# Hybrid encoder step: two input-projection units and the first convolution placed among the preceding tiles, and another order of the mixer's tail

**Profiler page.** One profiled execution on the slowest core, in us unless ns is written; L12 is line 12 of the kernel. 1 busy time (PEld: TensorE's weight loads), 2 busy tenths in 40 slices (PEclk: granted clock), 3 DMA queues, 4 the chain that ended last, 5 costly groups with the idle time before them and its releaser, 6 DMA issues.

```text
span 485.2 us, 7157 instructions; the slowest of 8 cores (478.4 to 485.2 us)
## 1 busy us (share of the span) xinstructions
PE 439.9 (91%) x2722; PEld 370.9 (76%) x2722; DVE 340.9 (70%) x620; ACT 223.4 (46%) x433; POOL 69.0 (14%) x91
## 2 busy tenths in 40 slices
PE   2999899999997958779969878999999999999997
PEld 1778787665655534435759868999999999999997
DVE  3964785684999899952256877978888888843530
ACT  3583244323127624254374455655566665633320
POOL 3899600000021130000001330000000000000000
PEclk9999999999899977959558989999999999999999
DMA  8954932132125000000003465555555555565640
GB/s 211 315 121 105 313 119 91 43 130 87 44 86 188 12 1 0 0 1 3 0 1 107 155 238 174 189 180 175 174 176 187 186 184 170 154 187 172 188 122 23
DMA packets 20475, 60.83 MB, mean 125 GB/s; under 512 B 3240, under 2 KB 6088, under 8 KB 20312
## 3 DMA queue, kind: packets, MB, share of 16 engines
q1 hardware_dynamic: 20440, 60.36, 39.4%
HBM read 58.42 MB, written 1.98 MB: 124 GB/s over the span
## 4 chain that ended last, share of the span: by engine, by line
PE 63%; DVE 20%; DMA 8%; ACT 3%; issue 3%; SPq 3%; DVEq 0%; ACTq 0%
PE bank L234 14%; PE bank L236 14%; PE bank L235 14%; PE bank L1456 7%; DMA pre_raw<-in_x_pre 5%; PE bank L1513 4%; DVE s_v L1229 3%; DVE s_t L958 3%; DMA bias_by_distance<-rel 3%; PE bank L1620 2%; DVE sig L997 2%; DVE x_gain L1394 1%; DVE minus L1056 1%; PE bank L1579 1%; PE bank L1569 1%
## 5 line engine op out<-in xcount | busy, mean ns | idle before, releaser
L1513 PE MATMUL bank<-w_c,pre_raw 128*128 128x256 f32 x224 | 54.2, 398 | 10.7 <-DVE w_c L972 9.5
L1456 PE MATMUL bank<-x_own,w_raw 128*128 128x320 f32 (+3 forms) x192 | 60.7, 474 | 0.0
L1513 PEld LDWEIGHTS bank<-w_c,pre_raw 128*128 128x128 f32 x224 | 43.9, 200 | 18.3 <-issue 12.4
L234 PE MATMUL bank<-xf_hi,w_hi 128*128 128x264 f32 (+1 forms) x184 | 53.6, 291 | 3.6 <-DVE xf_lo L1379 3.1
L236 PE MATMUL bank<-xf_hi,w_lo 128*128 128x264 f32 (+1 forms) x192 | 55.2, 288 | 0.0
L235 PE MATMUL bank<-xf_lo,w_hi 128*128 128x264 f32 (+1 forms) x184 | 52.9, 288 | 0.0
L1456 PEld LDWEIGHTS bank<-x_own,w_raw 128*128 128x128 f32 x192 | 36.7, 195 | 20.8 <-issue 8.1
L234 PE MATMUL bank<-xf_hi,w_hi_more 128*128 128x262 f32 (+1 forms) x168 | 47.8, 284 | 1.4 <-DVE w_lo L966 1.4
L235 PE MATMUL bank<-xf_lo,w_hi_more 128*128 128x262 f32 (+1 forms) x168 | 47.7, 284 | 0.0
L236 PE MATMUL bank<-xf_hi,w_lo_more 128*128 128x264 f32 (+1 forms) x160 | 45.5, 284 | 0.0
L580 POOL TENSOR_TENSOR w_lo<-w_raw,w_hi 128x1024 fp32r<-128x1024 f32 x7 | 17.5, 2494 | 174.9 <-ACT w_hi L673 174.9
(11 more groups left out here) (285 smaller groups left out, 1105.0 us busy)
## 6 DMA issues: line engine op xcount, KB each, us to landing
w_raw<-in_w_gu SPq DMA_DIRECT2D x24, 512.0 KB, 3.4
w_raw_more<-in_w_gu SPq DMA_DIRECT2D x20, 512.0 KB, 3.3
pre_raw<-in_x_pre SPq DMA_DIRECT2D x14, 512.0 KB, 11.2
w_raw<-in_w_z SPq DMA_DIRECT2D x12, 512.0 KB, 3.4
w_raw<-in_w_o SPq DMA_DIRECT2D x8, 512.0 KB, 3.3
w_raw_more<-in_w_dn SPq DMA_DIRECT2D x8, 512.0 KB, 3.7
w_raw<-in_w_dn SPq DMA_DIRECT2D x8, 512.0 KB, 3.8
x_own<-in_x_own SPq DMA_DIRECT2D x4, 480.0 KB, 13.4
```

The source lines that it names most:

```text
L234: pe.matmul(out, s_hi, m_hi, start=first, stop=False)
L1456: ins = pe.matmul(b[:, 0:n], raw[raw_slot(u)][:, c], x_own[:, k, at:at + n], start=(k == 0), stop=(k == KD - 1))
L1513: pe.matmul(b[:, 0:D_CONV], pre_raw[j % PRE_RAW][:, k, :], wc[:, k, :], start=(k == 0), stop=(k == KD - 1))
```

**Starting point.**

- time, median of 3: 487.09 us
- the profiled execution, its own time: 486.97 us
- span of the slowest core in it: 485.2 us (cores 478.4 to 485.2)
- busy: TensorE (PE): 439.9 us, 91%
- busy: VectorE (DVE): 340.9 us, 70%
- busy: ScalarE (ACT): 223.4 us, 46%
- PE busy, 60 to 120 us / 160 to 180 / 200 to 210: 59.4 of 60 / 13.7 of 20 / 4.5 of 10
- DVE busy, 80 to 120 us / 160 to 210: 25.7 of 40 / 49.1 of 50
- granted TensorE clock, 60 to 120 / 210 to 220 / 230 to 240 / 240 to 260: 1.00 / 0.50 / 0.52 / 0.56
- one sum over a preceding tile on DVE (L1041): 1938 ns, 14 of them

**Reference program.**

```python
z = rmsnorm(x, norm_mix) @ w_in
za, zg, zq, zk, zv, zc = split(z)
a = za * sigmoid(zg)                               # conv group, 256 channels
a, conv_new = causal_dwconv(a, conv_past, w, b)    # 31 taps
o_a = silu(layernorm(a, g, b))
q, k = rmsnorm(zq), rmsnorm(zk)                    # per head, 8 and 2 heads of 64
o_b = banded_window_attention(q, k, zv, ...)       # own chunk of 64 and the 2 before
h = scan(a_bar, b_bar * zc)                        # SSM, state 64, 16 groups
y = Re(c_mat h) + d * zc;  zz = gelu(y)
o_c = zz * sigmoid(zz @ w_glu + b_glu)
x = x + concat(rmsnorm(o_a), rmsnorm(o_b), rmsnorm(o_c)) @ w_out
h = rmsnorm(x, norm_ffn)
x = x + (silu(dwconv3(h @ w_gate)) * (h @ w_up)) @ w_down
```

**Modification.**

`g0` and `a0` become the first two units and are computed after the preceding tile 10 (`AFTER_TILE`), with 3 tiles still to come. On VectorE the gating and the first 9 taps of the first convolution stand between and behind the sums of tiles 11 to 13, taps 9 to 19 ahead of `r_sums`, the rest ahead of, behind and after the first half of the SSM. Of the units that stay, the SSM products over the preceding tiles (`r`) follow `c0` and no longer `c1`, and the `bu` products follow `k` and `g1`, no longer `a0` and `q0`. In the attention loop the second half of the SSM and its output come one step earlier or more; `gelu`, the gates' products, the layer norm's root and row, and the gates' sigmoids come ahead of the sums of squares of the attention outputs and the `silu`.

```diff
-Z_UNITS = ("c0", "c1", "k", "g0", "g1", "a0", "q0", "q1", "q2", "q3", "v", "a1")
+Z_UNITS = ("g0", "a0", "c0", "c1", "k", "g1", "q0", "q1", "q2", "q3", "v", "a1")
+AMONG, AFTER_TILE = 2, 10
-BU_AFTER = {"a0": range(4), "q0": range(4, 8)}
+BU_AFTER = {"k": range(4), "g1": range(4, 8)}
...
# ScalarE: among the tiles, and the tail
+            if j == AFTER_TILE + 2:
+                z_out(0)
...
-            if u == Z["c1"]:
+            if u == Z["c0"]:
                 for p in range(PAIRS):
                     sums_out(p)
...
             if i == STEPS:
                 act.wait_ge(*emptied("sum_a", 0))
                 for t in range(2):
                     group_square(hsq[t], omix[:, t, :], D_CONV)
-            if i == STEPS + 1:
                 for t in range(2):
                     gelu(t)
-
+            if i == STEPS + 1:
+                group_root(0)
+
+        for o in range(2):
+            take(gl[o][:], slot(("glu", o))[:, 0:S_N], ("glu", o), ACT.Sigmoid, bias=S["b_glu"][:, o:o + 1])
         act.wait_ge(s_picked, 6)
         for m in range(QT):
             group_square(qz[m], omix[:, 2 + m, :], NHQ * HD)
-        for g in range(2):
-            group_root(g)
-        for o in range(2):
-            take(gl[o][:], slot(("glu", o))[:, 0:S_N], ("glu", o), ACT.Sigmoid, bias=S["b_glu"][:, o:o + 1])
...
+        group_root(1)
         mixed_hi(*MIXED[:4])
...
# VectorE: tiles, units, attention loop, tail
-            if j >= 6:
-                own_normed(j - 6)
-
+            if 6 <= j < 10:
+                own_normed(2 * j - 12)
+                own_normed(2 * j - 11)
+            if j == 11:
+                gated(0)
+                conv(0, 3)
+            elif j == 12:
+                conv(3, 6)
+
+        conv(6, 9)
...
         dve.wait_ge(s_us, 1 + ACT_TILES)
+        conv(9, 20)
         r_sums(0)
         r_sums(1)
         first_state()
-        gated(0)
-        conv(0, 8)
+        conv(20, 24)
         s5_turned_back(0)
-        conv(8, 10)
         s5_scan(0, 0)
         s5_scan(0, 1)
         s5_turned_on(0)
-        conv(10, 16)
+        s5_last(0)
+        conv(24, 28)
         head_inverse()
-        s5_last(0)
-        conv(16, 19)
         gated(1)
...
-            if i < 4:
-                conv(19 + 3 * i, 22 + 3 * i)
+            if i == 0:
+                conv(28, CONV_W)
         group_inverse(0)
+        for t in range(2):
+            scaled(t, 0, s_ln, S["ln_g"][:, t:t + 1])
         dve.wait_ge(s_o, STEPS)
         for k in range(2, 6):
             pick(k)
-        group_inverse(1)
-        for t in range(2):
-            scaled(t, 0, s_ln, S["ln_g"][:, t:t + 1])
-        for k in range(2, 6):
-            scaled(k, 1, s_mixed, S["heads"][:, k:k + 1])
         for o in range(2):
             dve.wait_ge(*emptied("glu", o))
...
+        group_inverse(1)
+        for k in range(2, 6):
+            scaled(k, 1, s_mixed, S["heads"][:, k:k + 1])
...
# TensorE
+            if j == AFTER_TILE:
+                for u in range(AMONG):
+                    z(u)
...
-            if i == STEPS:
+            if i == STEPS - 2:
                 state_output(1)
             if i == STEPS + 1:
                 group_sum(0, hsq, 2)
-
-        for o in range(2):
-            gates(o)
+                for o in range(2):
+                    gates(o)
+
+        group_row(0)
         group_sum(1, qz, 6)
-        for g in range(2):
-            group_row(g)
+        group_row(1)
         group_sum(2, hsq, 8)
         group_sum(3, uT, 10)
```

More of the change, by code:

```diff
@@ L186, in slot_order @@
         o.append(("pre", j))
+        if j == AFTER_TILE:
+            o += [("z", u) for u in range(AMONG)]
         o += {1: [("rel", 0)], 3: [("bt", 0)]}.get(j, [])
@@ L189, in slot_order @@
     for u, name in enumerate(Z_UNITS):
-        o.append(("z", u))
-        if name == "c1":
+        if u >= AMONG:
+            o.append(("z", u))
+        if name == "c0":
             o += [("r", p) for p in range(PAIRS)]
@@ L198, in slot_order @@
     o += [("y", 0)] + [("bu", 8 + i) for i in range(8)]
-    o += [("conv", 0), ("sum_a", 0), ("y", 1), ("sum_a2", 0), ("glu", 0), ("glu", 1), ("sum_b", 0), ("sum_silu", 0), ("sum_c", 0)]
+    o += [("conv", 0), ("y", 1), ("sum_a", 0), ("sum_a2", 0), ("glu", 0), ("glu", 1), ("sum_b", 0), ("sum_silu", 0), ("sum_c", 0)]
     return o
 SLOTS = 3
-BU_AFTER = {"a0": range(4), "q0": range(4, 8)}
+BU_AFTER = {"k": range(4), "g1": range(4, 8)}
 ORDER = {use: n for n, use in enumerate(slot_order())}
@@ L835, in _ @@
             pre_scaled(j)
-        for u in range(NZ):
+        for u in range(AMONG, NZ):
             if Z_UNITS[u][0] != "a":
@@ L1281, in _ @@
         dve.wait_ge(s_us, 1 + ACT_TILES)
-        lo(4)
+        conv(9, 20)
         r_sums(0)
-        lo(5)
         r_sums(1)
         first_state()
-        lo(6)
-        gated(0)
-        lo(7)
-        conv(0, 8)
-        lo(8)
+        conv(20, 24)
         s5_turned_back(0)
-        conv(8, 10)
-        lo(9)
         s5_scan(0, 0)
-        lo(10)
         s5_scan(0, 1)
         s5_turned_on(0)
-        lo(11)
-        conv(10, 16)
+        s5_last(0)
+        conv(24, 28)
         head_inverse()
-        s5_last(0)
-        conv(16, 19)
         gated(1)
@@ L1321, in _ @@
             elif i == 1:
-                lo(13)
-            elif i == 2:
                 for part in range(2):
                     s5_scan(1, part)
+            elif i == 2:
+                s5_turned_on(1)
             elif i == 3:
-                s5_turned_on(1)
+                lo(13)
             elif i == 4:
@@ L1339, in _ @@
             elif i == STEPS - 1:
+                s5_last(1)
+                y_out(1)
                 dve.wait_ge(*filled("sum_a", 0))
@@ L1345, in _ @@
                 ins.then_inc(*empty("sum_a", 0))
-            elif i == STEPS:
-                s5_last(1)
-                y_out(1)
-            if i < 4:
-                conv(19 + 3 * i, 22 + 3 * i)
+            if i == 0:
+                conv(28, CONV_W)
         group_inverse(0)
+        for t in range(2):
+            scaled(t, 0, s_ln, S["ln_g"][:, t:t + 1])
         dve.wait_ge(s_o, STEPS)
@@ L1791, in lay_out @@
     va, vg, vq, vk, vv, vc = (w_in[:, cut[i]:cut[i + 1]] for i in range(6))
-    w_z = units(np.concatenate([vc, vk, vg, va[:, :P], head_rows(vq.T).T, vv, va[:, P:]], axis=1))
+    w_z = units(np.concatenate([vg[:, :P], va[:, :P], vc, vk, vg[:, P:], head_rows(vq.T).T, vv, va[:, P:]], axis=1))
     wo = a["w_out"][0]
```

**Effect.** Run time went up by 3.6%.

The changed kernel takes 506.05 us against 487.85 us, both medians of 6 executions: ratio 1.036, 95% interval 1.032 to 1.041, 18 us slower. The comparisons leave executions out in which some cores show a lower clock than the kernel otherwise gets; here a low clock is part of the result, since every execution of the changed kernel has it on six to eight cores. The profiled execution took 505.12 us.

The account below looks back on a forecast made before the run. TensorE was taken to bound the stretch through the units, VectorE the attention loop, a chain over all engines the tail. +11 -5 -5 gave about +1 us, hence 488 us, range 480 to 495.

Parts of the forecast that it names:

- The late h0 makes TensorE stand some 10 us: Units before attention: h0 at about 120 instead of 107.9 us, bu products asked at about 109; units end some 11 later.
- Nine taps fewer shorten the attention loop by 5 us: Attention loop, bound by VectorE: 12 taps become 3, at 0.58 us each, about 5 us less.
- The tail gives 5 us: Tail: TensorE idles 6.4 us before the convolution group's sums; with sigmoids and silu earlier, about 5 us go.
- The clock costs 2 us, after the stall only: TensorE after the h0 stall: the clock may fall, 2 us more, counted within the +11.

Follow-up runs that it names:

- new tail alone: Kernel before with only the new order of second SSM half, gelu, gates, norms and sums in attention loop and tail: 497.97 us, 0.996 at usual clock.

**Why the prediction was wrong.**

The forecast was 488 us, range 480 to 495, as the sum of +11 us up to attention, -5 us in the attention loop and -5 us in the tail. Measured were 506.05 us, 18.2 us more than before. The main cause is TensorE's clock: granted at 0.81 from about 92 us to about 250 us in the profile, and low on six to eight of the eight cores in every execution, it costs 12.6 us, where the forecast had 2. The other 5.6 us are the new order. The two parts were told apart by running the changed kernel, instruction for instruction, with zeros for the weights of the input projection: it keeps the usual clock on all cores and took 493.43 us, inside the range. Within the changed kernel itself, cores at the low clock took 501.5 us on average and cores at the usual one 489.2. The price of the order is TensorE's wait for h0, the SSM state formed from the preceding tiles: without that wait, cores at the usual clock need 480.9 us, against 489.2 with it and 482.0 before.

The terms one by one, from the timelines of one profile of each kernel (us from the start: first scores of attention, first sum of squares of the convolution group, with which the tail begins, first product of w_out):

| | first scores | first sum | w_out |
|---|---|---|---|
| before, slowest core | 159.2 | 227.4 | 254.1 |
| changed, zero weights, slowest core | 168.9 | 232.6 | 260.2 |
| changed, slowest core | 176.7 | 243.0 | 271.3 |
| before, mean of 8 cores | 158.6 | 225.8 | 250.4 |
| new tail alone, mean of 8 cores | 157.9 | 222.6 | 249.5 |
| changed, zero weights, mean of 8 cores | 168.1 | 231.1 | 257.8 |

- **The late h0 makes TensorE stand some 10 us: right.** The forecast had the first instruction behind the preceding tiles (a reciprocal) at 88 us, the sums that form h0 at 101 and h0 at 120; the trace has 86.8, 99.7 and 118.7. On a core at full clock TensorE stood 8.9 us, and the unit g1 behind it took 7.4 us at half clock instead of 4.5. The first scores come 9.7 us later (forecast 11). With the SSM inputs one unit later and eleven taps moved behind h0 the kernel took 499.24 us, 6.8 us less, and on cores at the usual clock the mean span fell from 489.2 to 480.9 us.
- **Nine taps fewer shorten the attention loop by 5 us: the size nearly right, the cause only in part.** From the first scores to the first sum the stretch goes from 68.2 to 63.8 us on the slowest core, 4.4 less, and from 67.2 to 63.0 on the mean of eight. But the new tail alone, with all twelve taps left in the loop, already has 64.7: its order of the second SSM half and what follows gives 2.5 us, which the forecast did not count there, and 1.7 are left for the taps. That the sum of both comes near 5 is luck. At the low clock only 1.9 are left of it all.
- **The tail gives 5 us: wrong, in the sign too.** From the first sum to w_out it takes 27.6 us instead of 26.7 on the slowest core, and 26.7 instead of 24.6 on the mean of eight. The forecast read 6.4 us of standing ahead of the convolution group's second sums, where the trace has waits of 0.35 and 4.41 us, and it counted what goes, not what comes. The sigmoids with their table load of 1.28 us moved ahead of the squares of the attention outputs, for which TensorE now waits 4.38 us. Behind that wait its sums over them run at half clock, 5.25 us on every core, where before seven cores took 2.8 to 3.5 us and only the slowest 5.12. A root that waits for these sums adds 2.45 us. The new tail alone made the kernel 2 us faster, ratio 0.996 (0.993 to 0.999), and that gain came in the loop.
- **The clock costs 2 us, after the stall only: wrong, and the largest miss.** In the profile it fell to 0.81 at about 92 us, ahead of the stall at 114 us, and stayed there, but for stretches at half clock, to about 250 us. Six to eight cores had a low mean clock in every execution. A unit of 352 columns then takes 6.05 us instead of 4.98, and the whole costs 12.6 us. So the step that failed is the condition as much as the size: the clock did not wait for the stall. Taking the stall away left it in place (499.24 us). So did an early table load, which removes TensorE's only wait in the 26 us ahead of it, and two later weight loads (503.90 and 504.93 us).

What brings the low clock on is settled in part. It takes the data: with zeros for all weights of the input projection it was in 0 of 16 pairs of cores, with zeros for the two units among the tiles alone, run beside it, in 9 of 16, and in the changed kernel in 20 of 24. It also takes the instructions: the kernel before, on the real data, had it on 9 of 108 pairs. Which part of the new order matters is not shown. With the two units (128 columns of the input projection each) among the preceding tiles and real data, one pair or more was low in all 26 executions of five kernels (67 of 104 pairs). With these units behind the last tile it was in 4 of 5 executions (6 of 20 pairs), and the one without it took 487.98 us. The new tail alone had it in 9 of 12 executions, the kernel before in 7 of 27. So the two units are not needed; that they make it more common is suggested by the counts of pairs, but 5 executions don't show it. Which sum of load over engines and cores trips it stays open.

The Trainium skill, page TensorE: Matmul & The Clock Gate, section Part 1: The HAM clock gate, tells of a peak-current limiter that takes a die to 13/16 of the clock once three of its cores run dense matmuls, and says that all-zero operands don't trip it. The 0.81 in the rows and the run with zero weights (0 of 16 pairs) agree. Not the grain: here the cores came in pairs, as with cores 4 and 5 at 0.937 and 0.934 beside cores 6 and 7 at 0.894 and 0.897; and the kernel before ran all eight cores busy from 60 to 120 us at 1.00 in its profile. There the measurement decides.

**What to carry to other kernels.**

When work is pulled forward beside the bounding engine, follow the value that another queue will wait for: two units ahead of the last tiles and eleven taps at 0.58 us ahead of h0 made h0 come 11 us later, while its reader came no later, and TensorE stood for 8.9 us and ran at half clock behind it. When a wait is taken out of a tail, walk the new order through every engine, table loads included, before the wait is counted as gain, and compare the mean of all cores, not the slowest alone: one core before showed a tail of 26.7 us where the mean was 24.6. On a full chip look at the clock of every core first: another order of the same work can have a lower clock far more often (20 of 24 pairs of cores against 9 of 108), the slowest core sets the time, and a run of the same instructions with zero data tells what the clock costs (12.6 us here) from what the order costs (5.6 us).

**What the runs showed of the hardware.**

- A third level of TensorE's granted clock, 0.81, held over some 160 us apart from stretches at 0.50, in the changed kernel's profile; its last part, from 280 us on, then ran at 0.99, with TensorE busy for 213 of 220 us. In the kernel without the wait for h0, core 2 had it the other way round: 1.00 from 92 to 112 us, 0.87 from 280 to 480.
- It comes on pairs of cores (0 and 1, 2 and 3, 4 and 5, 6 and 7). In the same execution of the kernel without the wait for h0, core 2 at full clock began w_out at 250.8 us and core 0 at 0.81 at 262.1.
- The same instructions with zero weights never had it in 4 executions on 8 cores: 493.43 us against 506.05.
- One low pair sets the time: two kernels with 14 of 16 and 6 of 20 pairs at the low clock have the same median, 499.5 and 499.4 us, and the second took 487.98 us in the one execution without a low pair.
